# The first expert's rows halved by table products, and list places made on GpSimd

**Profiler page.** One profiled execution on the slowest core, in us unless ns is written; L12 is line 12 of the kernel. 1 busy time (PEld: TensorE's weight loads), 2 busy tenths in 40 slices (PEclk: granted clock), 3 DMA queues, 4 the chain that ended last, 5 costly groups with the idle time before them and its releaser, 6 DMA issues.

```text
span 773.0 us, 10896 instructions
## 1 busy us (share of the span) xinstructions
PE 733.4 (95%) x4006; PEld 597.7 (77%) x4006; DVE 588.6 (76%) x818; ACT 430.0 (56%) x513; POOL 96.3 (12%) x132
## 2 busy tenths in 40 slices
PE   3899999999999999999999989999999999999995
PEld 3777999987877776878888757888887888888872
DVE  6967999797763545424666789888989899889888
ACT  5652334256445455651230336787786877887755
POOL 5010000000110000000000136311121111122002
PEclk9899999999999999999999999999999999999998
DMA  9665313420273111261359939999999999999163
GB/s 247 184 208 184 110 56 109 164 70 1 89 296 110 55 56 55 59 215 56 109 127 392 336 121 363 405 393 396 403 392 371 387 398 397 395 397 389 41 235 156
DMA packets 105394, 172.50 MB, mean 223 GB/s; under 512 B 21216, under 2 KB 42032, under 8 KB 105164
## 3 DMA queue, kind: packets, MB, share of 16 engines
q1 hardware_dynamic: 94928, 152.84, 55.7%
q0 software_dynamic: 4896, 12.95, 4.3%
q10 hardware_dynamic: 5532, 6.20, 2.4%
HBM read 161.61 MB, written 21.10 MB: 236 GB/s over the span
## 4 chain that ended last, share of the span: by engine, by line
PE 86%; DVE 7%; ACT 3%; issue 1%; ACTq 1%; POOL 1%; DVEq 0%; POOLq 0%
PE low L1160 17%; PE low L1161 17%; PE low L1162 17%; PE wide L1160 7%; PE wide L1162 7%; PE wide L1161 7%; PE wide L1568 2%; DVE m_lo L2023 1%; PE low L1445 1%; PE low L1405 1%; PE wide L1376 1%; ACTq L746 1%; PE low L1575 1%; PE wide L1383 1%; PE wide L1581 1%
## 5 line engine op out<-in xcount | busy, mean ns | idle before, releaser
L2023 DVE TENSOR_TENSOR m_lo<-m_raw,m_hi 128x2048 fp32r<-128x2048 f32 x95 | 215.0, 2290 | 28.0 <-ACT m_hi L1014 27.2
L1014 ACT ACTIVATE m_hi<-m_raw 128x2048 fp32r<-128x2048 f32 x95 | 179.6, 1918 | 24.4 <-PE low L1162 23.9
L1160 PE MATMUL low<-m_hi,xe_hi 128*128 128x512 f32 x256 | 102.8, 401 | 2.4 <-DVE m_lo L2023 1.9
L1162 PE MATMUL low<-m_hi,xe_lo 128*128 128x512 f32 x256 | 100.0, 391 | 0.0
L1161 PE MATMUL low<-m_lo,xe_hi 128*128 128x512 f32 x256 | 99.7, 389 | 0.0
L1160 PE MATMUL low<-hT_hi,w_hi 128*128 128x512 f32 (+1 forms) x240 | 94.7, 395 | 3.7 <-DVE hT_lo L1754 2.5
L1718 DVE TENSOR_TENSOR w_lo<-raw,w_hi 128x2048 fp32r<-128x2048 f32 x28 | 64.1, 2290 | 39.1 <-ACT w_hi L741 38.9
L1161 PE MATMUL low<-hT_lo,w_hi 128*128 128x512 f32 (+1 forms) x240 | 92.4, 385 | 0.0
L1162 PE MATMUL low<-hT_hi,w_lo 128*128 128x512 f32 (+1 forms) x240 | 91.9, 383 | 0.0
L741 ACT ACTIVATE w_hi<-raw 128x2048 fp32r<-128x2048 f32 x28 | 53.5, 1911 | 16.6 <-PE wide L1162 8.3
L1160 PEld LDWEIGHTS low<-m_hi,xe_hi 128*128 128x128 f32 x256 | 48.0, 188 | 15.4 <-DVE m_lo L2023 5.0
(11 more groups left out here) (423 smaller groups left out, 1408.5 us busy)
## 6 DMA issues: line engine op xcount, KB each, us to landing
m_raw<-in_w_gate SPq DMA_DIRECT2D x32, 1024.0 KB, 8.3
m_raw<-in_w_up SPq DMA_DIRECT2D x32, 1024.0 KB, 7.9
m_raw<-in_w_down SPq DMA_DIRECT2D x31, 1024.0 KB, 8.9
raw<-in_w_in SPq DMA_DIRECT2D x19, 1024.0 KB, 6.1
raw<-in_w_out SPq DMA_DIRECT2D x4, 1024.0 KB, 5.0
y<-y_dram SPq DMA_DIRECT2D x8, 512.0 KB, 6.7
table_dram<-table_row ACTq DMA_DIRECT2D x1, 2624.0 KB
strips<-table_dram SPq DMA_DIRECT2D x8, 264.0 KB, 4.0
```

Source lines behind the costliest of these rows:

```text
L1014: nc.scalar.activation(m_hi[n % MS][:, :], (m_spare if is_last(n, j) else m_raw[slot])[:, :], ACT.Copy).then_inc(q["m_hi_ready"], 1)
L1160: nc.tensor.matmul(outp, lh, rh, start=first, stop=False)
L1162: return nc.tensor.matmul(outp, ll, rh, start=False, stop=last)
L2023: v.tensor_tensor(m_lo[n % MS][:, :], (m_spare if is_last(n, j) else m_raw[n % MR])[:, :], m_hi[n % MS][:, :].bitcast(F32), ALU.subtract). ...
```

**Starting point.**

| what | value |
|---|---|
| time, median of 3 runs (lowest, highest) | 778.35 us (776.97, 778.81) |
| profiled execution: its own time | 774.83 us |
| profiled execution: span | 773.0 us |
| TensorE (PE) busy | 733.4 us, 95% |
| VectorE (DVE) busy | 588.6 us, 76% |
| ScalarE (ACT) busy | 430.0 us, 56% |
| GpSimd (POOL) busy | 96.3 us, 12% |
| VectorE `m_lo` splits, 95 | 215.0 us, 2.29 us each |
| chain that ended last | PE 86%, DVE 7%, ACT 3% |

**Reference program.**

```python
def _moe(h, w_router, b_router, w_gate, w_up, w_down):
    ...
    scores = jax.nn.sigmoid((hf @ w_router).astype(jnp.float32))
    sel_score = scores + b_router
    ...
    best_group = jnp.argmax(group_score, axis=-1)
    ...
    _, idx = lax.top_k(jnp.where(in_group, sel_score, -jnp.inf), TOPK_EXPERTS)
    w_sel = jnp.take_along_axis(scores, idx, axis=-1)
    w_sel = w_sel / w_sel.sum(-1, keepdims=True)
    combine = (jax.nn.one_hot(idx, N_EXPERTS, dtype=jnp.float32) * w_sel[..., None]).sum(1)
    y = jnp.zeros((n_tok, D), jnp.float32)
    for e in range(N_EXPERTS):
        he = jax.nn.silu(hf @ w_gate[e]) * (hf @ w_up[e])
        y = y + combine[:, e:e + 1] * (he @ w_down[e])
    return y.reshape(B, T, D).astype(h.dtype)
```

**Change tried.**

- `place0`, an f32 table of the first expert's list, takes the place of `slots[0]`; `facts0` is its f32 companion.
- Channels 0 to 511 of that expert's `xe` are now 16 products of `h1` (the tokens, still on the chip) with `place0`. The gathered rows are turned for channels 512 to 1023 alone, after the first unit of products.
- The first expert's units are loaded and multiplied in the order gate first half, up first half, gate second half, up second half; gate and up have a bank each as before.
- The places (`dest`) are made by GpSimd, with comparisons in place of the shift and halving sums in place of reductions; VectorE only copies the ranks out of PSUM for it. The order of VectorE's splits and table parts is changed.
- TensorE's filler products: 8 before the ranks where there were 7, and 3 before the first list where there were 16 behind the second.

```diff
@@ -236,9 +236,12 @@
         grp_t = at("grp", [P, TT, GROUPS], F32, 43)
         grp2_t = at("grp2", [P, TT, GROUPS], F32, 43.0625)
         pairs = at("pairs", [P, TT * GROUPS, 6], F32, 43.125)
-        rank_i = at("rank_i", [P, TT, NE], I32, 43.5)
         facts = at("facts", [P, TT, NE, 2], F16, 43.75)
         slots = [at(f"slots{i}", [P, TT, P], F16, 44 + i if i < 4 else 48 + i) for i in range(8)]
+        place0 = at("place0", [P, TT, P], F32, 52)
+        facts0 = at("facts0", [P, TT, 2], F32, 54)
+        rank_f, entry_f, entry_t = [at(n, [P, TT, NE], F32, 54.25 + i / 4) for i, n in enumerate(("rank_f", "entry_f", "entry_t"))]
+        entry_g = at("entry_g", [P, TT, 1], F32, 55)
         count_up = at("count_up", [P, P], F32, A0 + 145)
 
         m_raw = [at(f"m_raw{i}", [P, UNIT], F32, A0 + (32 + 8 * i if i < MR - 1 else 0)) for i in range(MR)]
@@ -299,7 +302,7 @@
             z_part h_loaded vm_ready meta_loaded
             late_consts z_added h1t_done h1t_used h1t_out h1_ready h1_stored
             wsum_done wsum_ready router_done scores_ready chosen_ready  dest_ready  listed lists_loaded lists_ready
-            m_hi_ready m_lo_ready m_used xe_done xe_half_hi xe_half_lo xe_hi_ready xe_lo_ready gate_ready hid_ready hd_done
+            m_hi_ready m_lo_ready m_used xe_done xe_half xe_half_hi xe_half_lo xe_hi_ready xe_lo_ready gate_ready hid_ready hd_done
             hd_hi_ready hd_lo_ready y_out passed pool_move all_scattered
             sel_ready sel_done sel_out yl_hi_ready yl_lo_ready part_ready sum_done
             var2_ready out_ready out_stored
@@ -499,7 +502,7 @@
             sp.wait_ge(q["y_lo"], KC)
             sp.wait_ge(q["ba_done"], KC)
 
-            order = [(0, 0), (0, 1), (0, 2), (0, 3)]
+            order = [(0, 0), (0, 2), (0, 1), (0, 3)]
             for e in range(1, NE - 1):
                 order += [(e, 0), (e, 1), (e, 2), (e, 3), (e - 1, 4), (e - 1, 5)]
             e = NE - 1
@@ -661,6 +664,19 @@
             pool.wait_ge(q["lists_ready"], 2)
             early_gather(1)
             pool.wait_ge(q["dest_ready"], 1)
+            over_t = lambda c: c.rearrange("p (o x) -> p o x", o=1).to_broadcast([P, TT, c.shape[1]])
+            every = lambda t: t[:, :, :]
+            step(nc.gpsimd.tensor_scalar(every(entry_f), every(rank_f), float(LISTS), None, ALU.mult))
+            step(nc.gpsimd.tensor_tensor(every(entry_f), every(entry_f), over_t(rconst[:, NE:2 * NE]), ALU.add))
+            for full_lists in range(1, TILES_E):
+                step(nc.gpsimd.tensor_scalar(every(entry_t), every(rank_f), float(P * full_lists), float(NE - P * LISTS), ALU.is_ge, ALU.mult))
+                step(nc.gpsimd.tensor_tensor(every(entry_f), every(entry_f), every(entry_t), ALU.add))
+            for k, one in enumerate((tmp_r[3], tmp_r[4])):
+                step(nc.gpsimd.tensor_tensor(every(entry_t), every(entry_f), every(one), ALU.mult))
+                for w in (8, 4, 2):
+                    step(nc.gpsimd.tensor_tensor(entry_t[:, :, 0:w], entry_t[:, :, 0:w], entry_t[:, :, w:2 * w], ALU.add))
+                step(nc.gpsimd.tensor_tensor(entry_g[:, :, :], entry_t[:, :, 0:1], entry_t[:, :, 1:2], ALU.add))
+                step(nc.gpsimd.tensor_copy(dest[:, k * TT:(k + 1) * TT], entry_g[:, :, :].rearrange("p i o -> p (i o)")))
             for k in range(2 * TT):
                 if k == 2 * TT - 2:
                     pool.wait_ge(q["lists_ready"], 4)
@@ -1071,12 +1087,12 @@
 
             act.sem_inc(q["y_out"], 1)
 
-            act.wait_ge(q["xe_done"], 1)
-            for half, done in ((0, "xe_half_hi"), (1, "xe_hi_ready")):
+            for half, turned_in, done in ((0, "xe_half", "xe_half_hi"), (1, "xe_done", "xe_hi_ready")):
+                act.wait_ge(q[turned_in], 1)
                 nc.scalar.activation(xe_hi[:, 4 * half:4 * half + 4, :], bank[6 + half][:, :].rearrange("p (c x) -> p c x", c=4), ACT.Copy).then_inc(q[done], 1)
             act.dma_start(m_spare[:, :].rearrange("p (c n) -> p c n", c=4), expert_unit(NE - 1, MU - 1)).then_inc(q["load_consts"], 16)
             m_split_hi(3)
-            silu_gate(0, 2)
+            silu_gate(0, 3)
             m_split_hi(4)
             act.wait_ge(q["xe_done"], 2)
             act.wait_ge(q["m_used"], 3)
@@ -1540,7 +1556,7 @@
             router_fold(3)
 
             pe.wait_ge(q["h1t_out"], PARTS[TT - 1])
-            for _ in range(7):
+            for _ in range(8):
                 nc.tensor.matmul(bank[6][:, :], ident[:, :], g1[:, 0:512], start=True, stop=True)
             pe.wait_ge(q["chosen_ready"], 1)
             for i in range(TT):
@@ -1580,33 +1596,40 @@
                 for _ in range(count):
                     nc.tensor.matmul(bank[6][:, :], m_hi[0][:, 0:P], m_hi[0][:, 0:512], start=True, stop=True)
 
+            pe.wait_ge(q["m_hi_ready"], 1)
+            keep_running(3)
             pe.wait_ge(q["chosen_ready"], 2)
             for i in range(TT):
-                mm = nc.tensor.matmul(bank[3][:, 0:2], slots[0][:, i, :], facts[:, i, 0, :], start=(i == 0), stop=(i == TT - 1))
+                mm = nc.tensor.matmul(bank[3][:, 0:2], place0[:, i, :], facts0[:, i, :], start=(i == 0), stop=(i == TT - 1))
             mm.then_inc(q["router_done"], 1)
+            for c in range(KC // 2):
+                for i in range(TT):
+                    mm = nc.tensor.matmul(bank[6][:, c * P:(c + 1) * P], h1[:, i, c * P:(c + 1) * P], place0[:, i, :], start=(i == 0), stop=(i == TT - 1))
+            mm.then_inc(q["xe_half"], 1)
             pe.wait_ge(q["chosen_ready"], 3)
-            for e in range(2):
-                for i in range(TT):
-                    mm = nc.tensor.matmul(bank[2][:, 2 * e:2 * e + 2], slots[e][:, i, :], facts[:, i, e, :], start=(i == 0), stop=(i == TT - 1))
+            for i in range(TT):
+                nc.tensor.matmul(bank[2][:, 0:2], place0[:, i, :], facts0[:, i, :], start=(i == 0), stop=(i == TT - 1))
+            for i in range(TT):
+                mm = nc.tensor.matmul(bank[2][:, 2:4], slots[1][:, i, :], facts[:, i, 1, :], start=(i == 0), stop=(i == TT - 1))
             mm.then_inc(q["router_done"], 1)
-            pe.wait_ge(q["m_hi_ready"], 1)
-            keep_running(16)
-            tokens(0, 16)
-            pe.wait_ge(q["lists_ready"], 3)
             for _ in range(4):
                 nc.tensor.matmul(bank[4][:, :], m_hi[0][:, 0:P], m_hi[0][:, 0:512], start=True, stop=True)
             for u in range(4):
-                if u == 2:
+                if u == 1:
+                    pe.wait_ge(gathered[0], 16)
+                    for c in range(KC // 2, KC):
+                        mm = nc.tensor.transpose(wide[1][:, c * P:(c + 1) * P], xg[0][:, c * P:(c + 1) * P], ident[:, :])
+                    mm.then_inc(q["xe_done"], 1)
+                if u == 3:
                     pe.wait_ge(q["xe_lo_ready"], 1)
                     tokens(1, 16)
-                if u == 3:
                     for t in range(2, TABLES):
                         pe.wait_ge(q["chosen_ready"], t + 2)
                         for i in range(TT):
                             mm = nc.tensor.matmul(bank[2][:, 2 * t:2 * t + 2], slots[t][:, i, :], facts[:, i, t, :], start=(i == 0), stop=(i == TT - 1))
                     mm.then_inc(q["router_done"], 1)
-                pe.wait_ge(q["xe_lo_ready" if u else "xe_half_lo"], 1)
-                m_unit(u + 1, u % MS, bank[u // 2][:, :], u % 2, xe_hi, xe_lo)
+                pe.wait_ge(q["xe_lo_ready" if u >= 2 else "xe_half_lo"], 1)
+                m_unit(u + 1, u % MS, bank[u % 2][:, :], u // 2, xe_hi, xe_lo)
             hidden(0)
 
             def expert_pe(j, s):
@@ -2056,6 +2079,7 @@
             v.scalar_tensor_tensor(out=tmp_r[1][:, TT - 1, :], in0=bank[1][:, 256 + (TT - 1) * NE:256 + TT * NE], scalar=rstd1[:, TT - 1:TT], in1=wsum[:, NE:GW],
                                    op0=ALU.mult, op1=ALU.add).then_inc(q["wsum_ready"], 1)
             step(v.tensor_scalar(facts[:, :, :, 0], entry[:, 0:TT].rearrange("p (i o) -> p i o", o=1).to_broadcast([P, TT, NE]), 1, None, ALU.add))
+            step(v.tensor_scalar(facts0[:, :, 0:1], entry[:, 0:TT].rearrange("p (i o) -> p i o", o=1), 1, None, ALU.add))
 
             dve.wait_ge(q["scores_ready"], 2)
             scores, sel, pick, one1, one2, t0, t1, t2 = tmp_r[:8]
@@ -2108,6 +2132,7 @@
                 v.tensor_tensor(hd_lo[:, :, :], bank[3][:, :].rearrange("p (c x) -> p c x", c=F // P), hd_hi[:, :, :].bitcast(F32), ALU.subtract).then_inc(q["hd_lo_ready"], 1)
 
 
+            step(v.tensor_copy(facts0[:, :, 1:2], one2[:, :, 0:1]))
             step(v.tensor_copy(facts[:, :, :, 1], full(one2)))
             dve.wait_ge(q["router_done"], 2)
             ranks = bank[1][:, 0:TT * NE].rearrange("p (i x) -> p i x", i=TT)
@@ -2133,35 +2158,27 @@
                 step(v.tensor_scalar(w1, second, float(S), -1.0, ALU.mult, ALU.add))
```

(40 more changed lines are left out.)

**Estimate beforehand.** TensorE was taken to bound this stage and all that follows: 778.35 us, minus 1 for the earlier start, plus 8 for TensorE's standstill behind the late third gather, gave about 785 us, range 777 to 790.

**Outcome.** The kernel now needs 1.3% more time.

| | median | lowest to highest | runs |
|---|---|---|---|
| before | 777.66 us | 776.67 to 778.81 | 4 |
| after | 787.76 us | 786.63 to 788.38 | 4 |

The changed kernel takes 1.0129 times as long (95% interval 1.011 to 1.0149): 10.1 us more. The profiled execution took 787.26 us with a span of 784.5 us, 11.5 us above the span of before. The profiled execution of the kernel before, at 774.83 us, was quicker than each of its four timed runs, so the two profiles lie further apart (12.4 us) than the medians.

A forecast was written before the change was run, and what follows sets the result against it.

The forecast's parts named there:

- The delay of the places: GpSimd's 20 list-place operations: 7 us alone, standing still during VectorE splits, places ready at 470 to 477 us, not 457.5.
- The standstill: TensorE at the turn of the third gather's rows, due at 486.84 us: stands still for about 8 us.
- 9 to 18 us late: Third gather, starting at 484 to 490 us and landing 4.5 to 9.4 later, against its rows' turn at 486.84.
- The early start: First unit of products starts near 458.5 us, not 461.16; gain of 1 us, not 3, at turning hidden rows.
- The other side: GpSimd's small operations slip between splits, gather lands in time, whole 3 us kept: 775.5 us; faster by over 0.3%: 0.12.

**Why the prediction was right.**

**The main cause.** The list places made on GpSimd became ready at 474.3 us where VectorE had them at 457.6, so the gather of the third expert's rows, which GpSimd issues behind six list scatters, was issued at 487.3 instead of 471.9. TensorE, which takes its work in program order, stood still for 8.75 us until the rows came. With this arithmetic alone put into the kernel before, the kernel took 787.56 us, as much as the whole change (787.76); with the places back on VectorE and the rest kept it took 777.69 us, and with the third and fourth gathers moved ahead of the scatters, and all of the change kept, 777.12 us (before: 777.66, and 777.29 beside these runs). The forecast was 785 us by this mechanism: a gain of 1 us from an earlier start and a loss of 8 us from TensorE's standstill, 7 us in all where 10.1 us were measured.

**The delay of the places (right).** It was forecast that 20 small GpSimd operations take 7 us alone, can start only near 459, stand still while a VectorE split runs, and end between 470 and 477. They started at 459.2, took 15.1 us, of which about 7.3 us are the operations and 7.8 us the standing, and ended at 474.3. The row it rested on, a scatter of 2.79 us that ended 0.9 us after a split, looks like the same effect: in the trace after, the held operations of the places end 0.05 to 0.25 us after the split that they met, and the held scatters 0.8 to 0.9 us after theirs. Of the arithmetic, the Trainium skill says so under "SBUF — State Buffer", section "SBUF: two separate sides": a VectorE operation with two SBUF inputs and a GpSimd operation that reads SBUF exclude each other; whichever starts first holds the shared ports for its whole instruction, and the other waits. The traces agree, by the starts that they give: the cast of four columns took 0.19 us free and 2.12 us behind a split that had started 0.26 us earlier, and a sum of four columns took 0.20 us where it started 0.01 us ahead of a split (471.90 and 471.91), and 2.34 us, with the two gathers moved ahead, where it started 0.02 us behind the same split (471.65 and 471.63).

**The standstill (right, forecast at about 8 us).** The third gather was forecast to be issued at 484 to 490, to land 4.5 to 9.4 us later, and so to miss the turn of its rows, due at 486.84. It was issued at 487.3, its rows came 8.8 us later, and TensorE waited for 8.75 us. The "9 to 18 us late" that the forecast put between these numbers doesn't follow from them: by them the rows land 1.7 to 12.6 us behind the turn. The 8 us that it used lie near the middle of that span, and that they came so close is in part luck.

**The early start (mis-sized, small).** The first unit did start early, at 458.15 where 458.5 was forecast, but the gain of 1 us at the hidden rows was none: they came 0.33 us later. Three waits ate it, one behind the other. The gathered half landed late (TensorE waited 1.06 us), for that gather was issued 0.45 us later and its issue now met the first split and took 2.36 us instead of 1.21. VectorE too stood idle, 2.67 us, for that half, with the third split behind it in its order; so the third unit waited 0.97 us for this split. And the fifth split waited 0.57 us for its rounded part, which ScalarE makes behind the gate: the gate now needs the third unit of products where it needed the second, and started at 469.48 instead of 467.09. The hidden rows stand behind the fifth split. The forecast had the wait of the third unit and the five splits, but neither the late half nor the later gate. That the half is what sets off the other two is read from the waits of one trace; no run takes it away.

**The clock (left out).** The forecast's sum ended at 785 us, with nothing in it for TensorE's clock; 787.76 were measured. Between TensorE's turn of the third gather's rows and the next turn it lost another 2.5 us (9.25 us late at the first, 11.8 at the second). The stretches of TensorE in the changed kernel, with busy time, granted clock, DMA share and GB/s, show why:

```profile
476.00:487.00 11.00, 10.97 (x50) 1.00 0.94 285
487.00:496.00 9.00, 0.34 (x2) 0.73 1.04 401
496.00:502.00 6.00, 5.91 (x19) 0.55 0.32 102
```

After the standstill the clock was at the lower level, 1.2 GHz. Eight turned blocks took 1.97 us instead of 1.03, and the products behind them started every 0.43 us instead of every 0.23, before the rate of 2.4 GHz came back near 501.3. With 8.75 us of waiting, 2.5 us of slow work and 0.3 us lost ahead of it, the 11.5 us between the spans of the two profiles are accounted for. The Trainium skill, "TensorE: Matmul & The Clock Gate", section "What's actually happening", has the array at half clock after a stretch of idleness; the 0.55 of this stretch, of which the last 0.7 us ran at the full rate, agrees.

**The other side (not met).** The case named for a faster kernel, small GpSimd operations that slip between the splits, didn't happen: in all three kernels with that arithmetic on GpSimd it took 15.1 to 15.8 us. The forecast of what it would give if the gather came in time, the whole 3 us of the earlier start, was wrong too. With the gather in time (two gathers moved ahead, 777.12 us) the kernel only equalled the one before (777.29), since the early start had been lost by the hidden rows already.

**What to carry to other kernels.**

Before work is moved to an idle engine, look at what that engine has queued behind it: here 15 us of arithmetic on a GpSimd that was busy for 12% of the span of the kernel before held back a gather, and the gather held back TensorE. In an in-order queue, put what the critical engine will need ahead of what nobody waits for yet; moving two gathers ahead of eight scatters took all of the 10 us away. A start that comes 3 us earlier is worth what remains of it at the next meeting point, so follow it through every engine that must supply the following units.

**What was not expected of the hardware.**

The time of a small GpSimd operation hardly followed its size: 0.32 us for two inputs of 64 columns, 0.83 us for three operations of 32, 16 and 8 columns together, 0.19 us for a cast of four. What it cost was set by whether a VectorE operation of two SBUF inputs was running when it started: 0.19 or 2.12 us for the same cast. Beside a VectorE operation that reads one of its two inputs from PSUM, an operation of 64 columns took its free 0.32 us. The issue of an indirect DMA shows the same: 0.94 to 1.2 us free, 1.9 to 3.1 us where it started while a split was under way, and 0.95 us where it started 0.28 us ahead of one (458.18 and 458.46).

A similar idle time didn't always cost the clock. Ahead of the first hidden rows TensorE waited 2.12 us in the changed kernel and worked on at a granted clock of 1.00; in the profiled run with the gathers moved ahead it waited 2.13 us and then ran its next stretch at half the rate, as these stretches of that run show (with the places back on VectorE it waited 2.13 us too, and the granted clock then was 0.60 and 0.55):

```profile
476.00:478.00 2.00, 2.00 (x6) 0.53 0.94 354
478.00:480.00 2.00, 2.00 (x7) 0.62 1.06 390
480.00:482.00 2.00, 2.00 (x11) 1.00 1.00 311
```

That explains the 1.6 us by which, with the gathers moved ahead, the turn of the third gather's rows came later than before without any wait for them. Why the clock fell in two of these runs and not in the changed kernel stays open.
